# 48 instead of 64 slots for each token tile of an expert in the mixture pass of a float32 encoder

**Trace summary.** The page is one execution under the profiler, slowest core; times in us unless marked ns, Lnnn a source line. Parts: engine busy times, 40 slices in busy tenths (PEclk is TensorE's granted clock), DMA queues, the critical chain, the costliest instruction groups (busy, mean ns, idle before and its releaser), DMA issues.

```text
span 1407.8 us, 21754 instructions
## 1 busy us (share of the span) xinstructions
PE 1379.2 (98%) x7543; PEld 1186.9 (84%) x7543; DVE 1132.1 (80%) x1224; ACT 930.2 (66%) x1067; POOL 21.4 (2%) x48
## 2 busy tenths in 40 slices
PE   8999999999999999999999999999999999999997
PEld 6999999999978878887887888788878878887885
DVE  3766664487589889888988988898899889879987
ACT  5645444343477767776776777677687777767775
POOL 2100000000000000000000000000000000000000
PEclk7999999999999999999999999999999999999999
DMA  8555555645479998999899899999989998998990
GB/s 272 193 185 179 181 182 187 210 151 180 152 264 338 373 363 320 360 367 367 319 362 372 318 367 362 363 323 356 370 322 363 359 371 316 361 374 318 361 352 30
DMA packets 205175, 417.44 MB, mean 297 GB/s; under 512 B 7556, under 2 KB 53700, under 8 KB 205140
## 3 DMA queue, kind: packets, MB, share of 16 engines
q1 hardware_dynamic: 204996, 416.44, 82.7%
q10 hardware_dynamic: 144, 0.52, 0.1%
HBM read 415.89 MB, written 1.05 MB: 296 GB/s over the span
## 4 chain that ended last, share of the span: by engine, by line
PE 95%; DVE 2%; ACT 1%; issue 1%; DMA 0%; ACTq 0%; SPq 0%; DVEq 0%
PE ps L1181 22%; PE ps L1180 22%; PE ps L1179 22%; PE ps L969 8%; PE ps L970 8%; PE ps L971 8%; PE ps L1213 2%; PE ps L1159 1%; DVE w_lo L677 1%; PE ps L1003 1%; PE ps L1170 1%; PE ps L1171 1%; ACT w_hi L485 1%; DMA tok<-x 0%; PE ps L1005 0%
## 5 line engine op out<-in xcount | busy, mean ns | idle before, releaser
L677 DVE TENSOR_TENSOR w_lo<-raw,w_hi 128x1024 fp32r<-128x1024 f32 x792 | 917.3, 1217 | 59.2 <-ACT w_hi L485 58.0
L485 ACT ACTIVATE w_hi<-raw 128x1024 fp32r<-128x1024 f32 x792 | 794.3, 1057 | 118.2 <-PE ps L1181 80.0
L1179 PE MATMUL ps<-w_hi,xg_hi 128*128 128x512 f32 x896 | 356.0, 397 | 7.6 <-DVE w_lo L677 6.0
L1181 PE MATMUL ps<-w_hi,xg_lo 128*128 128x512 f32 x896 | 354.9, 396 | 0.0
L1180 PE MATMUL ps<-w_lo,xg_hi 128*128 128x512 f32 x896 | 353.0, 394 | 0.0
L1179 PEld LDWEIGHTS ps<-w_hi,xg_hi 128*128 128x128 f32 x896 | 168.7, 188 | 48.0 <-DVE w_lo L677 9.1
L1180 PEld LDWEIGHTS ps<-w_lo,xg_hi 128*128 128x128 f32 x896 | 168.9, 188 | 38.8
L1181 PEld LDWEIGHTS ps<-w_hi,xg_lo 128*128 128x128 f32 x896 | 168.4, 188 | 37.4
L969 PE MATMUL ps<-n_hi,w_hi 128*128 128x258 f32 x656 | 187.8, 286 | 2.6 <-DVE n_lo L684 2.6
L970 PE MATMUL ps<-n_lo,w_hi 128*128 128x258 f32 x656 | 186.2, 284 | 0.0
L971 PE MATMUL ps<-n_hi,w_lo 128*128 128x258 f32 x656 | 185.9, 283 | 0.0
(11 more groups left out here) (170 smaller groups left out, 979.0 us busy)
## 6 DMA issues: line engine op xcount, KB each, us to landing
raw<-moe_w_gate SPq DMA_DIRECT2D x112, 1024.0 KB, 6.3
raw<-moe_w_up SPq DMA_DIRECT2D x112, 1024.0 KB, 7.3
raw<-moe_w_down SPq DMA_DIRECT2D x112, 1024.0 KB, 7.2
raw<-dense_w_gate SPq DMA_DIRECT2D x14, 1024.0 KB, 5.0
raw<-dense_w_up SPq DMA_DIRECT2D x14, 1024.0 KB, 5.0
raw<-dense_w_down SPq DMA_DIRECT2D x14, 1024.0 KB, 5.0
raw<-conv_w_in SPq DMA_DIRECT2D x12, 1024.0 KB, 5.2
raw<-conv_w_out SPq DMA_DIRECT2D x4, 1024.0 KB, 5.0
```

The costliest lines, as they stand in the source:

```text
L485: nc.scalar.activation(w_hi[:, q % RING, :], raw_sub(q), ACT.Copy).then_inc(hi_done, 1)
L677: nc.vector.tensor_tensor(w_lo[:, q % RING, :], raw_sub(q), w_hi[:, q % RING, :].bitcast(F32), ALU.subtract).then_inc(lo_done, 1)
L1179: mm(o, tok_hi, wh, start=first, stop=False)
L1181: return mm(o, tok_lo, wh, start=False, stop=last_one)
```

**Starting point.**

- time, median of 3 runs: 1411.58 us (1410.11 to 1412.3)
- time of the profiled execution: 1409.55 us, span 1407.8 us
- TensorE matmul busy: 1379.2 us, 98%
- TensorE weight load busy: 1186.9 us, 84%
- VectorE busy: 1132.1 us, 80%
- ScalarE busy: 930.2 us, 66%
- read from memory: 415.89 MB, 296 GB/s over the span
- chain that ended last: TensorE 95%, VectorE 2%, ScalarE 1%, issue 1%
- granted TensorE clock, 392 to 1393 us: 1.00

**Task.**

```python
def swiglu(h, w_gate, w_up, w_down):
    a = jnp.einsum('btd,df->btf', h, w_gate)
    u = jnp.einsum('btd,df->btf', h, w_up)
    return jnp.einsum('btf,fd->btd', jax.nn.silu(a) * u, w_down)

def moe_swiglu(h, router, w_gate, w_up, w_down):
    logits = jnp.einsum('btd,de->bte', h, router).astype(jnp.float32)
    top_v, top_i = lax.top_k(logits, TOP_K)                 # TOP_K = 2
    top_w = jax.nn.softmax(top_v, axis=-1)
    gates = jnp.sum(jax.nn.one_hot(top_i, N_EXPERTS, dtype=jnp.float32) * top_w[..., None], axis=-2)
    out = jnp.zeros_like(h)
    for e in range(N_EXPERTS):                              # N_EXPERTS = 8
        out = out + gates[..., e:e + 1] * swiglu(h, w_gate[e], w_up[e], w_down[e])
    return out
```

**Modification.** A tile gets 48 slots for an expert in a pass instead of 64. The gathered block, the accumulators of gate, up and down, the hidden block and its turned copies have 96 columns or partitions (CAP) instead of 128. A tile that has more than 48 tokens of an expert needs a second round of eight passes, and one with more than 96 a third; the tables of slots and places get a third set of columns, filled in a loop. The number of passes is 8 times one plus the number of limits (48, 96) that the largest count exceeds. The other engines' loops read the number of passes with the larger bound (not shown).

```diff
@@ -54,7 +54,9 @@
     Q_MOE = 2 * G_MOE
     LEAD = 4
     M_LEAD = 2
-    HALF = P // 2
+    HALF = 48
+    CAP = (SEQ // P) * HALF
+    ROUNDS = -(-P // HALF)
     N_BANDS = 3 * len(WINDOWS) + 6
     BEHIND = 5
     assert PASS_S % RING == 0 and KF % RING == 0
...
@@ -119,11 +121,11 @@
         perm = place("perm", A_AL, [P, TT, P], F32)
         xg_hi = place("xg_hi", A_AH + 8192, [P, KD, TT, HALF], F32R)
         xg_lo = place("xg_lo", A_AL + 8192, [P, KD, TT, HALF], F32R)
-        mT_hi = place("mT_hi", A_AH + 12288, [P, 4, P], F32R)
-        mT_lo = place("mT_lo", A_AL + 12288, [P, 4, P], F32R)
+        mT_hi = place("mT_hi", A_AH + 12288, [P, 4, CAP], F32R)
+        mT_lo = place("mT_lo", A_AL + 12288, [P, 4, CAP], F32R)
         y_hi = place("y_hi", A_AH + 14336, [P, D], F32R)
         y_lo = place("y_lo", A_AL + 14336, [P, D], F32R)
-        pick = place("pick", A_AH + 18432, [P, TT, P], F32)
+        pick = place("pick", A_AH + 18432, [P, TT, CAP], F32)
         pickT = place("pickT", A_AH + 19456, [P, TT, P], F32R)
         xg32 = place("xg32", A_NH, [P, KD, SEQ], F32)
         racc = place("racc", A_XN, [P, TT, D], F32)
...
@@ -149,12 +151,13 @@
         oh2 = place("oh2", region(64), [P, TT, E], F32)
         mask = place("mask", region(64), [P, TT, E], F32)
         gates = place("gates", region(64), [P, TT, E], F32)
-        slot_of = place("slot_of", region(160), [P, TT, 20], F32)
+        slot_of = place("slot_of", region(8 * (ROUNDS * E + 4)), [P, TT, ROUNDS * E + 4], F32)
         rank = place("rank", region(64), [P, TT, E], F32)
         rest = place("rest", region(64), [P, TT, E], F32)
-        place_of = place("place_of", region(160), [P, TT, 20], F32)
+        place_of = place("place_of", region(8 * (ROUNDS * E + 4)), [P, TT, ROUNDS * E + 4], F32)
         gw = place("gw", region(64), [P, 4, TT], F32)
         small = place("small", region(64), [P, 16], F32)
+        over = place("over", region(32), [P, ROUNDS - 1], F32)
         npass = place("npass", region(32), [P, 1], I32)
         assert at[0] <= nc.sbuf_usable_end, at[0] - nc.sbuf_usable_end
         eps, cmax, ssum, rstd, slot_gate, tss, warm = (small[:, 0:1], small[:, 1:2], small[:, 2:4],
...
@@ -620,12 +623,12 @@
                 act.wait_ge(sub_done, Q_MOE + PASS_S * (t + 1))
                 act.wait_ge(slot_gate_done, 1 + t + 1)
                 for h in range(2):
-                    nc.scalar.activation(y_hi[:, 512 * h:512 * h + 512], ps[:, 4 + h, :], ACT.Copy,
-                                         scale=slot_gate).then_inc(y_hi_done, 1)
+                    nc.scalar.activation(y_hi[0:CAP, 512 * h:512 * h + 512], ps[0:CAP, 4 + h, :], ACT.Copy,
+                                         scale=slot_gate[0:CAP]).then_inc(y_hi_done, 1)

             gathered(0)
             act.wait_ge(route_done, 1)
             with act.Fori(0, n_pass) as t:
                 turns = t * (PASS_S // (2 * RING))
                 for r in range(M_LEAD, PASS_S + M_LEAD):
...
@@ -634,13 +637,13 @@

                             act.wait_ge(sub_done, Q_MOE + PASS_S * t + up_step(s) + 4)
                             act.wait_ge(mul_done, 1 + STEPS * t + s)
-                            nc.scalar.activation(silu_m[:, :], ps[:, 0, :], ACT.Silu).then_inc(silu_done, 1)
+                            nc.scalar.activation(silu_m[0:CAP, :], ps[0:CAP, 0, :], ACT.Silu).then_inc(silu_done, 1)
                         if r == turn_after(s) + 1 + (BEHIND if s < STEPS - 1 else 3):
                             act.wait_ge(hid_turned, STEPS * t + s + 1)
-                            nc.scalar.activation(mT_hi[:, :, :], ps[:, 2, :], ACT.Copy).then_inc(mT_hi_done, 1)
+                            nc.scalar.activation(mT_hi[:, :, :], ps[:, 2, 0:4 * CAP], ACT.Copy).then_inc(mT_hi_done, 1)
                     if r == up_end(2) + 1 + BEHIND:
                         act.wait_ge(pickT_ready, t + 1)
-                        nc.scalar.activation(pickT[:, :, :], ps[:, 3, 0:TT * P], ACT.Copy).then_inc(pickT_done, 1)
+                        nc.scalar.activation(pickT[0:CAP, :, :], ps[0:CAP, 3, 0:TT * P], ACT.Copy).then_inc(pickT_done, 1)
                     if r == PASS_S + 1:
                         gathered(t + 1)
                     hi(Q_MOE + r, turns, t)
...
@@ -878,13 +881,18 @@

             dve.wait_ge(count_ready, 1)
             link(nc.vector.tensor_reduce(cmax, ps[:, 7, 0:TT * E], AX_X, ALU.max))
-            link(nc.vector.tensor_scalar(cmax, cmax, float(HALF), float(E), ALU.is_gt, ALU.mult))
+            for n in range(1, ROUNDS):
+                ins = nc.vector.tensor_scalar(over[:, n - 1:n], cmax, float(n * HALF), float(E), ALU.is_gt, ALU.mult)
+            link(ins)
+            link(nc.vector.tensor_reduce(cmax, over[:, :], AX_X, ALU.add))
             nc.vector.tensor_scalar(npass[:, :], cmax, float(E), None, ALU.add).then_inc(route_done, 1)
-            nc.vector.tensor_scalar(slot_of[:, :, E:2 * E], rank[:, :, :], -1.0 - HALF, None, ALU.add)
-            link(nc.vector.tensor_scalar(rest[:, :, :], place_of[:, :, 0:E], float(HALF), -float(P), ALU.is_ge, ALU.mult))
-            link(nc.vector.scalar_tensor_tensor(out=place_of[:, :, E:2 * E], in0=place_of[:, :, 0:E], scalar=float(HALF),
-                                                in1=rest[:, :, :], op0=ALU.add, op1=ALU.add))
-            link(nc.vector.tensor_copy(place_of[:, :, 2 * E:20], place_of[:, :, 0:20 - 2 * E]))
+            for n in range(1, ROUNDS):
+                older, at_ = slice((n - 1) * E, n * E), slice(n * E, (n + 1) * E)
+                nc.vector.tensor_scalar(slot_of[:, :, at_], rank[:, :, :], -1.0 - n * HALF, None, ALU.add)
+                link(nc.vector.tensor_scalar(rest[:, :, :], place_of[:, :, older], float(HALF), float(P), ALU.is_lt, ALU.mult))
+                link(nc.vector.scalar_tensor_tensor(out=place_of[:, :, at_], in0=place_of[:, :, older], scalar=-float(HALF),
+                                                    in1=rest[:, :, :], op0=ALU.add, op1=ALU.add))
+            link(nc.vector.tensor_copy(place_of[:, :, ROUNDS * E:ROUNDS * E + 4], place_of[:, :, 0:4]))

             dve.wait_ge(gap_exp, 1)
             link(nc.vector.tensor_scalar(gw[:, 2, :], gw[:, 1, :], 1.0, None, ALU.add))
...
@@ -905,8 +913,8 @@
                 for h in range(2):
                     at_ = slice(512 * h, 512 * h + 512)
                     dve.wait_ge(y_hi_done, 2 * t + h + 1)
-                    nc.vector.scalar_tensor_tensor(out=y_lo[:, at_], in0=ps[:, 4 + h, :], scalar=slot_gate,
-                                                   in1=y_hi[:, at_].bitcast(F32), op0=ALU.mult,
+                    nc.vector.scalar_tensor_tensor(out=y_lo[0:CAP, at_], in0=ps[0:CAP, 4 + h, :], scalar=slot_gate[0:CAP],
+                                                   in1=y_hi[0:CAP, at_].bitcast(F32), op0=ALU.mult,
                                                    op1=ALU.subtract).then_inc(y_lo_done, 1)

             def combined(t):
...
@@ -930,14 +938,14 @@
                         if r == up_end(s) + BEHIND:
                             dve.wait_ge(silu_done, 1 + STEPS * t + s + 1)
                             dve.wait_ge(sub_done, Q_MOE + PASS_S * t + up_end(s) + 1)
-                            nc.vector.tensor_tensor(hid_m[:, :], silu_m[:, :], ps[:, 1, :], ALU.mult).then_inc(mul_done, 1)
+                            nc.vector.tensor_tensor(hid_m[0:CAP, :], silu_m[0:CAP, :], ps[0:CAP, 1, :], ALU.mult).then_inc(mul_done, 1)
                         if r == turn_after(s) + (BEHIND if s < STEPS - 1 else 3):
                             dve.wait_ge(mT_hi_done, STEPS * t + s + 1)
-                            nc.vector.tensor_tensor(mT_lo[:, :, :], ps[:, 2, :].rearrange("p (k t) -> p k t", k=4),
+                            nc.vector.tensor_tensor(mT_lo[:, :, :], ps[:, 2, 0:4 * CAP].rearrange("p (k t) -> p k t", k=4),
                                                     mT_hi[:, :, :].bitcast(F32), ALU.subtract).then_inc(mT_lo_done, 1)
                     if r == up_end(2) + BEHIND:
                         dve.wait_ge(pickT_done, 1 + t + 1)
-                        nc.vector.tensor_copy(slot_gate, ps[:, 3, TT * P:TT * P + 1]).then_inc(slot_gate_done, 1)
+                        nc.vector.tensor_copy(slot_gate[0:CAP], ps[0:CAP, 3, TT * P:TT * P + 1]).then_inc(slot_gate_done, 1)
                         make_pick(t + 1)
                     if r == PASS_S + 1:
                         gathered(t + 1)
...
@@ -1167,13 +1175,13 @@
                     pe.wait_ge(y_lo_done, 2 * t + h + 1)
                     for tt in range(TT):
                         o = ps[:, (6, 2)[tt] + h, :]
-                        mm(o, pickT[:, tt, :], y_hi[:, 512 * h:512 * h + 512], start=True, stop=False)
-                        last = mm(o, pickT[:, tt, :], y_lo[:, 512 * h:512 * h + 512], start=False, stop=True)
+                        mm(o, pickT[0:CAP, tt, :], y_hi[0:CAP, 512 * h:512 * h + 512], start=True, stop=False)
```

(25 more changed lines are left out.)

**After the run.** Run time went down by 0.72%.

The changed kernel took 1401.47 us (median of 4 executions, 1398.79 to 1403.92) against 1411.49 us of the kernel before (1410.11 to 1412.3): a ratio of 0.9928, 95% interval 0.9914 to 0.9942, so 10 us faster. That lies under the forecast range of 1404 to 1414 us.

What follows compares the result with a forecast made beforehand. The prediction took the expert passes to be bound by TensorE, streaming 512 moving columns per matmul. It summed 1411.6 us, minus 1 us on the path, plus 0.5 us of routing, to 1411 us, range 1404 to 1414.

Steps and rivals of the forecast that it cites:

- no change likeliest: Whole kernel: the time stays within 0.2% of the kernel before, chance 0.65; faster 0.23, slower 0.12.
- The turns of the hidden block keep a stationary operand 128 columns wide.: Transposes of the hidden block in a pass: stationary width stays 128, so no gain was counted for them.
- The streams' pace: Expert passes: 504 streamed matmuls of 512 columns a pass still start 0.23 us apart, about 116 us.
- hidden already: Streamed matmuls: the weight load, 0.19 us, runs under the matmul before it, so narrowing it from 128 to 96 gains nothing.
- 0 to 1 us in all: Expert passes: the path gains next to nothing, as ScalarE and VectorE sat idle waiting for TensorE.
- The possible gain it named: Streamed matmuls: a narrower load might save 3 ns on each of 4032, 12 us, giving 1400 us; faster 0.23.
- The copies: Turned blocks in a pass: mT_hi 600 to about 500 ns, mT_lo 690 to about 540 ns, off the path.
- The routing: Ahead of the first pass: three or four more small dependent operations, about 0.17 us each, add 0.5 us once.
- The rival of a second round of eight passes: Expert passes: over 48 of a tile's 128 tokens for one expert adds 1001 us, ending at 2412 us; slower 0.12.

**Why the prediction was wrong.**

**The time.** The forecast held no change likeliest, 1411.0 us, range 1404 to 1414. Measured were 1401.5 us against 1411.5 us (ratio 0.9928, 0.9914 to 0.9942): 10 us faster, below the range.

**The main cause is the pace of the 224 turns of the hidden block**, the transposes that TensorE makes of it. Four of them took 0.44 us with 128 rows and 128 identity columns, and 0.33 us with 96 of both. With only these turns narrowed in the kernel before, a pass fell from 125.14 to 124.50 us (5.1 us over eight) and the kernel took 1406.49 against 1410.76 us, ratio 0.9961 (0.9946 to 0.9975). With only them made wide again in the changed kernel, a pass rose from 124.21 to 124.93 us, and it took 1408.39 against 1410.76 us of the kernel before, ratio 0.998 (0.9972 to 0.9989). So the turns bring 0.64 to 0.73 of the 0.94 us that a pass got shorter.

**The step that failed: "The turns of the hidden block keep a stationary operand 128 columns wide."** From this their time was taken to stay, as if the weight load set it. The stationary width is the same, but the operand that moves, the identity, shrank from 128 to 96 columns, and the number of rows with it. The loads of these turns did stay, as the forecast had it, and the pace fell all the same. The kernel before, then the changed one (weight loads of the turns, duration in ns as min/median/max):

```profile
L1213 PEld LDWEIGHTS ps<-ident,hid_m x224: 137/141/143, 414.5 to 1388.6; 128*128 128x128 f32 x112
...
L1221 PEld LDWEIGHTS ps<-ident,hid_m x224: 138/140/145, 416.3 to 1383.0; 96*128 96x128 f32 x112
```

The trace of before could have warned of this: right at the start, turns with 16 rows, 16 identity columns and the same 128 stationary columns have eight weight loads in 0.57 us, under 0.08 us each, at a granted clock of 1.00, so a load of this width is no floor at 0.11 us. That row of the kernel before, in the timeline:

```profile
8.59 0.57 PEld L989 LDWEIGHTS ps<-ident,tok 16*128 16x128 f32 x8 [0.33 <-issue]
```

And the changed kernel has the reverse case, the turning of pick (the table that says which token stands in which slot), with 96 stationary and 128 moving columns. The timeline before, where both are 128, and after:

```profile
437.81 0.38 PE L1244 MATMUL ps<-ident,pick 128*128 128x128 f32 x2
...
438.03 0.50 PE L1246 MATMUL ps<-gates,pick 128*128 x4
...
438.39 0.48 PE L1179 MATMUL ps<-w_hi,mT_hi 128*128 128x512 f32 x1
```

```profile
439.37 0.38 PE L1252 MATMUL ps<-ident,pick 128*96 128x128 f32 x2
...
439.59 0.42 PE L1254 MATMUL ps<-gates,pick 128*96 x4
...
439.87 0.45 PE L1187 MATMUL ps<-w_hi,mT_hi 128*96 128x512 f32 x1
```

Two turns take 0.22 us from their start to the start of the next group, 0.11 us each, with 96 stationary columns as with 128. So the stationary width doesn't set it. Rows and identity columns went down together in every run, so it isn't shown which of the two does.

**The streams' pace was right; the load "hidden already" was nearly right.** Streamed matmuls start 0.23 us apart before and after; their 512 moving columns are the same. But with the streams alone narrowed a pass took 124.87 instead of 125.14 us, 0.28 us less and 2.2 us over eight (ratio 0.9991, 0.9983 to 1.0, so the time alone can't tell it from nothing). Of this 0.16 us lie in the two stretches of a pass in which the engine waits for w_lo or turns pick. The forecast had "0 to 1 us in all" for the path. The possible gain it named, 3 ns for each of the 4032 streamed matmuls, isn't what happened: in the stretches with streams alone it is under 0.4 ns each.

**A small term was left out:** the four matmuls with the gates in each pass, which also have the narrower block as their stationary operand. They hold the chain for 0.34 us before, and also with only the turns or only the streams narrowed; in the changed kernel, and with only its turns put back, it is 0.26 us. That is 0.08 us a pass. Turns alone (0.64), streams alone (0.28) and this make 1.00 us, against 0.94 us measured for all together.

The Trainium skill, page "TensorE: Matmul & The Clock Gate", section "LDWEIGHTS (loading the stationary operand)", has the load go with the number of stationary columns, about columns / 1.2 ns, whatever the rows. For the step from 128 to 96 columns that is 27 ns, an estimate from the page. The loads of the streams agree in the step, 188 to 162 ns, while those of the pick turns fell by only 15 ns, from 140 to 125, as medians. That the rows don't matter agrees: loads of 128 columns for a turn took 141 ns with 128 rows, 140 with 96 and 137 with 16. By the page's figure a load of 128 columns would take 107 ns, also an estimate. The durations on record are longer, 188 ns in the streams and 141 ns in the turns, and the measurement decides; nor is 107 ns a floor for the pace, as the turns with 96 identity columns follow one another in 83 ns.

**The copies were right.** mT_hi fell from 600 to 491 ns and mT_lo from 690 to 556 ns, foreseen as about 500 and 540. TensorE's wait for w_lo stayed at 6.0 us. No run changed the copies alone; with the turns wide and the copies short a pass took 124.93 us, and with the streams narrow and the copies long 124.87 us, which leaves nothing for them to explain.

**The routing was right in kind and half the size.** From the start of the counting matmuls to the start of the instruction that writes the number of passes it was 3.31 us before and 3.55 us after, 0.24 us more against a forecast 0.5 us; the rest of the new operations ran beside the first gather. The shorter copies of the first gathered block gave 0.24 us back (0.61 and 0.70 us before, 0.50 and 0.57 us after).

**The rival of a second round of eight passes** (2412 us) didn't come: 896 matmuls in each group of the gate and up stream are eight passes.

**What stays open.** The passes sum to 7.5 us (0.94 us times eight); the medians lie 10.0 and 9.7 us apart in two series, with intervals that begin at about 8 us. In six profiled executions the start of the counting matmuls ahead of the first pass lay anywhere from 384.5 to 389.9 us, unordered by kernel, so traces of single executions can't place the last 2 us. The changed kernel's executions also spread more, over 5.1 and 7.3 us in the two series (1398.79 to 1403.92, 1399.08 to 1406.38) against 2.2 and 5.0 us of the kernel before, and in both the profiled one was the longest. What is different in its short ones, near 1399 us, was in no trace.

**What to carry to other kernels.**

Where one engine is busy for 98% of the span, the small instructions between the big ones count too: price each kind by the starts of its neighbours, not by the one operand whose size stays. Ask of each matmul which operand moves and which is loaded, and look in the trace for the same kind at another size; here the row with 16 identity columns could have moved the forecast by 6 us, 0.11 us for each of 56 sets. A load that is hidden in a steady stream can be open again behind a change of kind or a wait.

**What the runs showed of the hardware.**

All of this at the full granted clock (1.00 from 415 to 1390 us, 2.4 GHz). A float32 turn took 0.110 us with 128 rows and identity columns and 0.083 us with 96, about 0.86 ns a column in both. A streamed matmul took 0.23 us for 512 moving columns, 0.45 ns a column. A column of the turn thus cost nearly twice that of the stream. The load beside a turn took 141 ns for 128 columns, the load beside a streamed matmul 188 ns. The matmuls with gates that move a single column went, four of them, from 0.36 us (438.03 to 438.39) to 0.28 us (439.59 to 439.87) as their stationary width fell from 128 to 96, with rows and moving column the same: there the pace goes with the stationary width.
